# Second norm and router by halves of the tokens, slots released earlier, small parameters issued earlier

### What is the reference?

```python
cols = split_columns(modulate(rms_norm(x, g_norm1[l]), sh1, sc1) @ w_in[l])
x = x + ga1 * (concatenate([y_gla, y_loc]) @ w_out[l])
m = modulate(rms_norm(x, g_norm2[l]), sh2, sc2)
lg = m @ w_rg + b_rg                      # 4 groups: the best one
le = m @ w_re + b_re                      # 8 experts in it: the best two
# sorted by expert; for every expert e with tokens xb:
gt, up = split(xb @ w_in[e]); y = (silu(gt) * up) @ w_out[e]
x = x + ga2 * segment_sum(y * gate)       # then rms_norm(x, g_final) after the last layer
```

### Which lines change?

It has several parts. The second norm starts before the last output projections: the first half of the tiles is squared, turned and modulated there, and the router is computed by halves. The slots 5 and that of `w_out`'s first chunk are released by a semaphore of the last local projection (`pre`) in place of the last output projection. The small parameters of the next layer are issued ahead of the chunk of slot 6, no longer after all prefetch chunks. A refill's first chunk waits for the scatter count `b_scA` in place of `b_hid`. The router's logits are read straight from PSUM; a product for the next layer's modulation (`next`, 2) moves between the router's halves, and the reduction of its last quarters behind the tables. At the start the four warm-up products of TensorE go, the first modulation product goes ahead of the last tile's turning, a square-root table is loaded early, and three products are put before the first gated projection.

```diff
@@ def gla_steps(l):
-        if t == last:
-            steps.append(("ty", t))
-        steps += [("pre", t, 1), ("out", t - 1, 0), ("out", t - 1, 1)]
+        outs = [("out", t - 1, 0), ("out", t - 1, 1)]
+        if t < last:
+            steps += [("pre", t, 1)] + outs
+        elif nt == XT_TILES:
+            steps += outs + [("rms", 0), ("ty", t), ("pre", t, 1), ("turn", 0), ("modu", 0)]
+        else:
+            steps += [("rms", 0), ("rms", 1), ("ty", t), ("pre", t, 1), ("turn", 0), ("modu", 0)] + outs + [("rms", 2)]
...
-    return steps + [("out", last, 0), ("out", last, 1)]
+    return steps + [("out", last, 0), ("out", last, 1), ("rms", last)]
...
@@ routing
-            ins = dve.tensor_copy(big_t(logit), bank[:, 0:nt * (NE + NG)].rearrange("p (t n) -> p t n", t=nt))
...
+            logit = take(dve, l, "routerT")[:, 0:nt * (NE + NG)].rearrange("p (t n) -> p t n", t=nt)
...
@@ the queue of the weights
+                    if s == 5 or key == (l, "wout", 0):
+                        sp.wait_ge(s_pre, l + 1)
+                    elif s < 4:
                         sp.wait_ge(made, jobs.at[last_use(key)] + 1)
                     elif s == 4:
                         sp.wait_ge(made, jobs.at[(l, "o", LAYER_T[l] - 1)] + 1)
-                    elif s < 6:
-                        sp.wait_ge(made, jobs.at[(l, "out", LAYER_T[l] - 1, 1)] + 1)
...
                     elif s == 6:
+                        got(sp, "D", l, "routerT")
+                        if l + 1 < DEPTH:
+                            load_modulation(sp, l + 1)
+                            load_params(sp, l + 1)
                         sp.wait_ge(s_hd, 16 * sum(LAYER_T[:l + 1]))
                         sp.wait_ge(made, jobs.at[(l, "first", 1)] + 1)
...
-                got(sp, "D", l, "routerT")
-                if l + 1 < DEPTH:
-                    load_modulation(sp, l + 1)
-                    load_params(sp, l + 1)
-                else:
+                if l + 1 == DEPTH:
                     sp.dma_start(gfin, ...
...
                     for c in range(3):
-                        sp.wait_ge(b_out[l] if c == 2 else b_hid[l], gone + 0)
+                        sp.wait_ge((b_scA, b_hid, b_out)[c][l], gone + 0)
...
@@ TensorE, start
-            for _ in range(4):
-                ins = mm(bank[:, :], zT[:, 0:P], zT[:, :], start=True, stop=True)
...
-                norm_T(l, 0, TILES)
                 if l == 0:
-                    mod_product(0, 0)
...
+                    for t in range(TILES):
+                        pe.wait_ge(s_xn, t + 1)
+                        if t == TILES - 1:
+                            mod_product(0, 0)
+                        for k in range(KT - 1):
...
+                            ins = turned(t, k)
...
+                    bank = clear(0, "cgate", 0)
+                    for _ in range(3):
+                        mm(bank[:, :], ident, cst[:, 0:512], start=True, stop=True)
...
@@ TensorE, output projections and router
-                    product(clear(l, "out", t, h), t, h, (4, 5, 6, 7, 2, 3))
+                    ins = product(clear(l, "out", t, h), t, h, (4, 5, 6, 7, 2, 3))
+                    if t == nt - 1 and h:
+                        ins.then_inc(s_pre, 1)
...
-                norm_T(l, 1, nt)
-                bank = open_(l, "router")
-                for k in range(KT):
-                    got(pe, "AD"[k % 2], l, "norm", 1, k)
-                    for g in range(2):
-                        ins = mm(bank[64 * g:64 * g + NE + NG, 0:N // 2], wrt[:, k, :],
-                                 aT[:, k, N // 2 * g:N // 2 * (g + 1)], start=k == 0, stop=k == KT - 1)
+                clear(l, "router")
+                router_half(l, 0)
+                if l + 1 < DEPTH:
+                    mod_product(l, 2, "next")
+                half_T(l, 1)
+                ins = router_half(l, 1)
+                in_order(l, "router")
                 ins.then_inc(made, 1)
...
+            def half_T(l, half):
+                per = LAYER_T[l] // 2
+                for i in range(per):
+                    t = per * half + i
+                    pe.wait_ge(s_xn, norm_base(l, 1) + t + 1)
+                    for j in range(KT // 2):
...
+                        for kk in range(2):
+                            v = xn[:, t, :].rearrange("p (q k) -> p k q", k=KT)[:, 2 * j + kk, :]
+                            a = (kk * per + i) * P
+                            ins = tr(bank[:, a:a + P], v, ident)
...
+            def router_half(l, half):
+                per = LAYER_T[l] // 2
+                bank = PS[jobs.where[(l, "router")]]
+                for k in range(KT):
+                    got(pe, "AD"[k // 2 % 2], l, "norm", 1, half, k // 2)
+                    for t in range(per * half, per * (half + 1)):
+                        g, u = 64 * (t % 2), P * (t // 2)
+                        ins = mm(bank[g:g + NE + NG, u:u + P], wrt[:, k, :], aT[:, k, t * P:(t + 1) * P], start=k == 0,
+                                 stop=k == KT - 1, skip_group_check=True)
+                return ins
```

More of the change, by code:

```diff
@@ L151, in gla_steps, with half_jobs @@
         steps += [("ty", t - 1), ("pre", t, 0)]
-        if t == last:
-            steps.append(("ty", t))
-        steps += [("pre", t, 1), ("out", t - 1, 0), ("out", t - 1, 1)]
+        outs = [("out", t - 1, 0), ("out", t - 1, 1)]
[5 more added lines that the diff above has]
+            steps += [("rms", 0), ("rms", 1), ("ty", t), ("pre", t, 1), ("turn", 0), ("modu", 0)] + outs + [("rms", 2)]
         if t == 2:
             steps += [("next", 0), ("next", 1)]
-    return steps + [("out", last, 0), ("out", last, 1)]
+    return steps + [("out", last, 0), ("out", last, 1), ("rms", last)]
 def turned_jobs(name, i):
     return [((name, i, 0), "D"), ((name, i, 1), "D")]
+def half_jobs(half):
+    return [(("norm", 1, half, j), "AD"[j % 2]) for j in range(KT // 2)]
 def scan_jobs(l, opened):
@@ L208, in psum_jobs @@
     jobs += scan_jobs(l, opened)
-    jobs += [(("norm", 1, k), "AD"[k % 2]) for k in range(KT)]
-    jobs += [(("router",), "A"), (("routerT",), "D")]
-    jobs += [(("htok", t, h), "A") for t in range(nt) for h in range(2)]
     more = l + 1 < DEPTH
-    jobs += [(("next", 2), "A")] * more + [(("cnt",), "D"), (("pos",), "D"), (("blocks",), "D")]
+    jobs += [(("router",), "A")] * opened + [(("next", 2), "A")] * more + half_jobs(1) + [(("router",), "A")] * (not opened)
+    jobs += [(("routerT",), "D")] + [(("htok", t, h), "A") for t in range(nt) for h in range(2)]
+    jobs += [(("cnt",), "D"), (("pos",), "D"), (("blocks",), "D")]
     jobs += [(("next", 3), "A")] * more + [(("first", 0), ""), (("first", 1), "")]
-    jobs += (turned_jobs("nextT", 1) if more else [(("lists",), "D")]) + [(("tables",), "D")]
+    jobs += ([(k, "") for k, _ in turned_jobs("nextT", 1)] if more else [(("lists",), "D")]) + [(("tables",), "D")]
     return [((l,) + k, c) for k, c in jobs]
@@ L463, in build @@
         s_res = sem("residual_added")
+        s_pre = sem("last_local_projection_made")
         s_ddh = sem("exp_input_ready")
@@ L684, in route @@
             done(ins, "D", l, "tables")
+            if l + 1 < DEPTH:
+                for h in range(2):
+                    quarter(l + 1, 2 + h, l, "nextT", 1, h)
         def blocks_before(eng, at):
@@ L1032, in _ @@
                 act.activation(csil[:, :, v], craw[:, v, :], ACT.Silu).then_inc(s_csil, 1)
+            act.wait_ge(s_cst, 16)
+            act.activation(warm, const("eps"), ACT.Sqrt)
             load_modulation(act, 0)
@@ L1054, in root_of_squares, with norm @@
                 copy(rstd[:, t:t + 1], ss[:, t:t + 1], ACT.Sqrt, bias=const("eps"), scale=1.0 / D).then_inc(s_ss, 1)
-            def norm(l, n, tiles):
+            def norm(l, tiles):
                 for t in range(tiles):
-                    if l == n == 0 and t % XT_TILES == 0:
+                    if l == 0 and t % XT_TILES == 0:
                         act.wait_ge(s_in[t // XT_TILES], 16)
[L1061 to L1065, removed]
@@ L1067, in modulate, with second_norm @@
-            def modulate(l, n, tiles):
+                    root_of_squares(l, 0, t)
+            def second_norm(l, t):
+                root_of_squares(l, 1, t)
+                act.wait_ge(s_rstd, norm_base(l, 1) + t + 1)
+                act.activation(xn[:, t, :], X[:, t, :], ACT.Copy, scale=rstd[:, t:t + 1]).then_inc(s_xn, 1)
+            def modulate(l):
                 for k in range(0, KT, 2):
-                    bank = take(act, l, "norm", n, k)
-                    for v in range(2 if tiles == TILES else 1):
+                    bank = take(act, l, "norm", 0, k)
+                    for v in range(2):
@@ new lines, in modulate, with modulate_half @@
+                    done(ins, "A", l, "norm", 0, k)
+            def modulate_half(l, half):
+                act.wait_ge(s_modv, l + 1)
+                W = LAYER_T[l] * P // 2
+                v = half if W == 2 * P else 0
```

(118 more changed lines are left out.)

72 lines of the change are left out of this document (31 added, 41 removed).

### Where does the old version spend its time?

The page is one execution under the profiler, slowest core; times in us unless marked ns, Lnnn a source line. Parts: engine busy times, 40 slices in busy tenths (PEclk is TensorE's granted clock), DMA queues, the critical chain, the costliest instruction groups (busy, mean ns, idle before and its releaser), DMA issues.

```text
span 1426.9 us, 31310 instructions
## 1 busy us (share of the span) xinstructions
PE 1186.7 (83%) x12611; PEld 646.5 (45%) x12612; DVE 589.5 (41%) x1339; ACT 201.8 (14%) x426; POOL 203.4 (14%) x364
## 2 busy tenths in 40 slices
PE   6999999989989999766998799987888766666564
PEld 3446454455545554333554685544444433333232
DVE  2391163377767777534676451534111100100102
ACT  3103310430000000000000314132000000000001
POOL 3005011021111111100111030102111100100100
PEclk9999999999999999998999899999999988878887
DMA  9712663898999979999999555878999999999995
GB/s 336 275 59 79 246 240 122 308 401 331 418 422 418 412 307 417 423 418 419 420 420 414 212 175 184 305 292 331 417 417 374 423 420 418 423 418 421 422 416 235
DMA packets 107159, 485.37 MB, mean 340 GB/s; under 512 B 9975, under 2 KB 28995, under 8 KB 91122
## 3 DMA queue, kind: packets, MB, share of 16 engines
q1 hardware_dynamic: 99442, 472.05, 82.7%
q0 software_dynamic: 5648, 8.99, 1.8%
q10 hardware_dynamic: 2032, 3.82, 0.7%
HBM read 485.90 MB, written 4.23 MB: 344 GB/s over the span
## 4 chain that ended last, share of the span: by engine, by line
PE 54%; SPq 21%; DMA 9%; DVE 6%; issue 5%; ACT 3%; DVEq 0%; POOL 0%; ACTq 0%; POOLq 0%
SPq L802 20%; PE bank L1632 12%; PE bank L1657 7%; PE bank L1324 7%; PE bank L1506 6%; PE bank L1647 5%; PE bank L1426 4%; PE bank L1275 3%; DVE resid L1753 2%; DMA ring<-in_expert_w_out 2%; DMA work<-in_expert_w_out 2%; DMA ring<-in_expert_w_in 2%; DMA states<-in_expert_w_in 2%; PE bank L1342 2%; ACT msb L1020 2%
## 5 line engine op out<-in xcount | busy, mean ns | idle before, releaser
L1632 PE MATMUL bank<-ring,msb 128*32 128x256 f32 x3456 | 229.4, 410 | 79.1 <-DMA ring<-in_expert_w_in 58.9
L1753 DVE TENSOR_TENSOR resid<-bank,resid 128x512 f32<-128x512 f32 x384 | 238.0, 682 | 112.4 <-PE bank L1657 112.4
L1020 ACT ACTIVATE msb<-bank 128x256 f32<-128x256 f32 (+2 forms) x190 | 69.2, 364 | 907.9 <-PE bank L1632 816.4
L1632 PEld LDWEIGHTS bank<-ring,msb 128*32 128x32 f32 x3456 | 109.8, 116 | 187.2 <-DMA ring<-in_expert_w_in 76.4
L2022 DVE COPY msb<-bank 128x256 f32<-128x256 f32 x85 | 35.6, 419 | 282.9 <-PE bank L1596 282.8
L1647 PE MATMUL bank<-ring,msb 128*32 128x256 f32 x1728 | 112.8, 404 | 34.0 <-DMA ring<-in_expert_w_out 26.3
L981 POOL COPY work<-work 128x256 f32<-128x256 f32 x86 | 34.5, 401 | 688.0 <-issue 351.3
L1657 PE MATMUL bank<-work 32*128 32x256 f32 x1376 | 104.0, 418 | 5.1 <-DVE msb L2045 4.5
L971 POOL DMA_INDIRECT work<-h_rows,gidx x86 | 89.2, 1037 | 73.9 <-POOL gidx L968 73.0
L1324 PE MATMUL bank<-actT,ring 128*128 128x256 f32 (+1 forms) x320 | 97.2, 465 | 0.5 <-ACT actT L1071 0.5
L1647 PEld LDWEIGHTS bank<-ring,msb 128*32 128x32 f32 x1728 | 56.4, 114 | 78.2 <-issue 30.4
(11 more groups left out here) (265 smaller groups left out, 1119.8 us busy)
## 6 DMA issues: line engine op xcount, KB each, us to landing
ring<-in_expert_w_in SPq DMA_DIRECT2D x82, 2048.0 KB, 31.3
ring<-in_expert_w_out SPq DMA_DIRECT2D x41, 2048.0 KB
ring<-in_w_mod SPq DMA_DIRECT2D x24, 2048.0 KB, 11.1
actT<-in_expert_w_in SPq DMA_DIRECT2D x21, 2048.0 KB
states<-in_expert_w_in SPq DMA_DIRECT2D x21, 2048.0 KB
work<-in_expert_w_out SPq DMA_DIRECT2D x21, 2048.0 KB
ring<-in_w_in SPq DMA_DIRECT2D x7, 2048.0 KB, 9.2
ring<-in_w_out SPq DMA_DIRECT2D x4, 2048.0 KB
```

What stands on the lines that cost most here:

```text
L1020: return act.activation(o, i, func, **kw)
L1632: ins = mm(PS[1][q, 0:256], xeT[:, c % 2, BLK * (c // 2):BLK * (c // 2 + 1)], w[:, k, 256 * g:256 * (g + 1)], start=c == 0, stop=c == KT - 1)
L1753: ins = tt(v, PS[4 + g].rearrange("p (t n) -> p t n", t=2), v, ALU.add)
```

### How long did it take before?

| what | value |
|---|---|
| median of three runs | 1429.09 us (1427.83 to 1432.21) |
| profiled execution: its own time, its span | 1428.74 us, 1426.9 us |
| TensorE (PE) busy | 1186.7 us, 83% of the span |
| VectorE (DVE), ScalarE (ACT), GpSimd (POOL) busy | 589.5, 201.8, 203.4 us |
| HBM read over the span | 485.90 MB, with writes 344 GB/s |
| largest shares of the chain that ended last | PE 54%, the issuing queue (SPq) 21%, DMA 9%, DVE 6% |

### Did it help?

Run time went down by 0.66%.

The changed kernel takes 1420.67 us, the median of six runs (1418.43 to 1423.74), against 1429.55 us for six runs of the kernel before: a ratio of 0.9934 with a 95% interval of 0.9917 to 0.9952, or 8.9 us less. The profiled execution took 1419.92 us, its span is 1418.1 us, 8.8 us shorter.

A forecast was written before the change was run, and what follows sets the result against it. The prediction took TensorE as the limit until about 254 us and the DMA queue once the experts run. Its terms, 5 + 0.5 + 3.5 = 9 us faster, gave 1420 us, range 1410 to 1428.

The forecast's parts named there:

- the first term: Layer 0's weight queue: closing two DMA idle gaps returns only TensorE's own waits for weights before 500 us, estimated 5 us.
- The DMA gaps of layer 0: Idle stretches at 270 to 274 and 326 to 330 us; about 15 us of transfer advanced, 5 us estimated to come back.
- The parameters, moved ahead, fill a wait: Layer 0, gap from 326 to 330 us: small parameters issued earlier use waiting time, so refills can leave at once; no separate size.
- The norm and router by halves: Layer 0: the router's 5.35 us halve on the path, but first-half turning and a moved product stand in front; 0.5 us.
- Layer 1, 3.5 us from the router's half and the scatter: Layer 1: no product moved, router halves, scatter frees a refill's first slot some 2 us sooner; 3.5 us together.
- The start counts as nothing: Start of kernel: warm-up lay beside the norm, weights' arrival holds the first product, which may run slower without warm-up; counted nothing.

### Why was the prediction right?

The prediction was 1420 us, from three terms of 5, 0.5 and 3.5 us; 1420.67 us were measured. The main cause of the 8.9 us is the order and the release of the weight queue: the slots freed by the last local projection, the small parameters ahead of the chunk of slot 6, and a refill's first chunk freed by the scatter, which TensorE runs between that chunk's part of the hidden product and the second chunk's. With its three edits alone the kernel before took 1421.51 us in place of 1429.94, 8.4 us less; with them undone and all else changed it took 1431.6 us, at a ratio of 1.0013 to the kernel before.

A lead, below, is the time by which a step starts earlier than in the kernel before, read from VectorE's one selection matrix per block of 32 tokens. In the profiled execution the lead of 8.79 us at block 22 of layer 1 is made up of 1.88 us from the start, 1.72 up to block 1 of layer 0, 1.15 from there to block 12, 1.60 to block 31, 0.38 to block 18 of layer 1, and 2.06 from there to block 22. So the way was right, but that the sum came out within 1 us is in part luck: the first term was too large, and a step of the scatter in layer 0 and the start, counted as nothing, made up for it.

- *The DMA gaps of layer 0 give 5 us, as only TensorE's own waits come back.* Right in its mechanism, too large in size. The first refills left at 315.94 us in place of 328.84, and much less than these 12.9 us was worth time. The wait lies before block 11: from block 10 to block 12 pass 23.30 us in the kernel before and 20.70 in the changed one, so 2.60 us came back (2.70 with the queue's edits alone), after 1.5 had been lost at block 4. With the slots' release and the parameters' place both put back, the kernel took 1425.49 us, 4.8 us more, but that is mostly another wait, which the prediction didn't have and the kernel before doesn't make: 3.7 us at block 2. The rows of h (the modulated tokens, kept in HBM), which GpSimd gathers for each block, are stored while the prefetch still fills the DMA engines. The slowest of the four stores then lands 19.8 us after its issue (15.2 us in the changed kernel, 16.4 in the one before), and the gather behind it, issued just after two chunks of 2 MB, takes 7.03 us. With the slots' release alone put back the store took 19.2 us, but the gather less than 4.4, and block 2 lost 0.2 us. The Trainium skill says (DMA: Bandwidth & Descriptors, Issuing engines are not separate DMA queues) that transfers started by different engines run on the same 16 DMA engines and interleave; these traces agree, as ScalarE's stores and GpSimd's gather took that much longer beside chunks of the weight queue.
- *The parameters, moved ahead, fill a wait.* Only half right. They took the wait and then held up the chunks of slots 6 and 7, which went out at 313.82 and 314.27 us in place of 308.20 and 308.63. Block 4 loses 1.5 us on it, and what the earlier refills give from block 10 to 12, 2.6 us, pays that back. With their place alone undone the lead goes from 5.22 us at block 2 to 5.42 at block 12, without the loss and without the gain, and the kernel took 1420.59 us: nothing either way.
- *The norm and router by halves, 0.5 us in layer 0.* Right in size. Block 1 was 1.7 us earlier than the start explains (a lead of 3.60 against 1.88 us), with the queue's edits alone 0.1 us; but at block 12 the leads beyond the start are 2.9 and 2.6 us, so only 0.3 us lasts. Without the earlier prefetch the halves even cost: with the slots' release and the parameters' place put back, and with all three edits undone, block 12 lags by 2.0 and 2.3 us more than the start.
- *Layer 1, 3.5 us from the router's half and the scatter.* This term was put together wrongly. The router's half left no lead in layer 1: 7.95 us when its expert chunks were first issued (931.63 to 923.68 us), 6.70 at its first block. The scatter alone made the step of 2.06 us (blocks 18 to 22). But it makes one in layer 0 too, of 1.52 us at blocks 29 to 31, that the prediction hadn't counted. With a refill's first chunk alone waiting for the hidden product again both steps went, and the kernel took 1424.0 us, 3.3 us more. So the term was of the right size and lay half in the other layer.
- *The start counts as nothing.* Neither shown nor refuted, as it differs from execution to execution. The three products put before the first gated projection hold the granted clock at 1.00 where it was 0.67 before, and the first eight gated matmuls take 3.60 us in place of 5.37. But without the warm-up the first product of the weights comes out at different lengths: in seven profiled executions of the new start it took 1.92 or 1.93 us four times, and 2.90, 3.30 and 3.64 us in the others. At 187 us the lead lies between 3.65 us and a lag of 4.29 us. Of these 8 us 4.6 are there at the first gated matmul (22.86 against 27.46 us), and the rest arises later, where the granted clock from 120 to 130 us is 1.00 in the one and 0.67 in the other. The Trainium skill says (TensorE: Matmul & The Clock Gate, Part 1) that the throttled clock is the default and that activity releases it; the three longer first products agree in time, but the records agree in only one of them, with a granted clock of 0.79 from 16 to 20 us, and show 1.00 in the other two.

How the scatter works is seen at the two places where the DMA stands idle for a slot (in the kernel before at a share of 0.57 from 500 to 520 us, and of 0.87 from 1090 to 1100). There a refill leaves as soon as its block allows: in layer 0 the issue that stood at 508.45 us came at 501.88 us, 6.57 us earlier, while the blocks around it led by only 4.7. The 1.9 us between are the scatter's advance: with the first chunk alone waiting for the hidden product again the issue came at 504.05 us, 4.40 us earlier than before, just the lead of the blocks around it. In layer 1 the issue at 1090.52 us came at 1081.94, 8.58 us earlier at a lead of 6.7, which makes 1.9 us again. Behind the first place the DMA sets the pace (416 to 426 GB/s from 520 to 760 us), and most of the advance is kept, 1.52 us.

The costs of undoing don't add up: the slots and parameters cost 4.8 us, the first chunk 3.3, together 8.1, and all three 10.9 us, where the same edits gave the kernel before 8.4 us. Part of this is the wait at block 2 for the rows of h, which in these traces only the halved norm without the earlier prefetch makes: 3.7 us with the slots and parameters put back, 2.7 us (a lag of 2.30, then 4.99) with all three undone. Not settled is the rest: the profiled execution without all three began 6.2 us later than that of the changed kernel, so the start may be in it, and the halves were not tried without the new start.

### What carries over to other kernels?

In a queue of prefetches that is served in order, look at each idle stretch of the DMA for what the head of the queue waits for, and at what stands behind it: releasing slots by their true last readers and moving small loads out of the way of refills was worth 8.4 us here, and halving the 5.35 us of the router beside it 0.3 us that lasted. Where the DMA set the pace after a stall, an earlier release at the stall was mostly kept: a wait shorter by 1.9 us gave steps of 1.5 and 2.1 us. Small loads issued in front of large ones are not free; count the issues behind them. And what it costs to undo an edit in the changed kernel need not be what it gave to the kernel before: here 3.7 of 4.8 us were a wait that neither of the two kernels makes, only one with part of the edits, so try an edit both ways.

### What did the runs show of the hardware that was not expected?

The issue of one 4 KB load (`gnorm`), with chunks of 2 MB in front of it, held the weight queue for 6.50 us before, 7.62 us after, and between 5.48 and 10.27 us over the nine kernels profiled; in the kernel before the issue of all small parameters took 18.5 us (309.06 to 327.55 us). And a profile of one execution shows a start that another doesn't have: the lead at 187 us differed by 8 us between kernels with the same code up to there.
